# The second block's attention: where the mask is added, the sink is counted and the exponentials are scaled

## The diff under test

For the masked units the mask is added by a product of the identity with the mask table onto the 128 columns of the scores' bank, after the scores of both units of the pair. The buffer with the sink column goes: the maximum is taken from the bank, then the smaller of its negative and the negated sink is kept (128x1), the sink's exponential is a 128x1 operation of ScalarE, and VectorE adds it to the sum (128x1). This holds for all units of kind A, masked or not. The scaling of the exponentials by the reciprocal goes from VectorE to GpSimd, for all units of all kinds, 96 in the two layers.

```diff
@@ -1864,9 +1864,9 @@
                 self.order = order + [("fc2", 7)]
                 self.w2 = [("wout", l, j) for j in range(4)] + [(name, l, f, j) for name, f in self.order for j in range(2)]
                 self.buf2 = [work[:, WORK - CW * (i + 1):WORK - CW * i] for i in range(3)]
-                self.sc = [work[:, WORK - CW + 516 * i:WORK - CW + 516 * i + 516] for i in range(2)]
+                self.sinks = small[:, 40:44]
                 wk, at = area(scratch)
-                self.pr = [wk(516) for _ in range(4)]
+                self.pr = [wk(512) for _ in range(4)]
                 self.pT = [work[:, WORK - 3 * CW + 512 * i:WORK - 3 * CW + 512 * i + 512] for i in range(4)]
                 assert at[0] <= WORK - 3 * CW
                 self.s4 = [small[:, 16 + 4 * i:20 + 4 * i] for i in range(5)]
@@ -2026,6 +2026,11 @@
                 st.wait_ge(pool, "proj", "vB")
                 st.wait_ge(pool, "cos", "kB")
                 pool.tensor_copy(self.rows32(self.kC), bc(self.rows32(self.kr), 8)).then_inc(st.pool("shared keys"), 1)
+                st.wait_ge(pool, "shared keys")
+                for u in range(len(self.units)):
+                    n, p = self.heads(u)[2], self.pr[u % 4]
+                    st.wait_ge(pool, "rd", u)
+                    pool.tensor_scalar(p[:, 0:n], p[:, 0:n], self.s4[u % 5][:, 2:3], None, MUL).then_inc(st.pool("p", u), 1)
 
 
 
@@ -2100,6 +2105,8 @@
                 for i in range(len(self.units) // 2 + 2):
                     for u in self.pair(i):
                         self.pe_scores(pe, u)
+                    for u in self.pair(i):
+                        self.pe_mask(pe, u)
                     for ev in self.between[i][0:1]:
                         self.pe_late(pe, ev)
                     for u in self.pair(i - 1):
@@ -2158,7 +2165,18 @@
                     st.wait_ge(pe, "qrope", (h - 8) // 2 * 2)
                     st.wait_ge(pe, "evicted", ("uk", h - 8))
                     st.wait_ge(pe, "shared keys")
-                mms(pe, b[:, 0:n], [(lq, lk)]).then_inc(st.pe("scores", u), 1)
+                t = pe.matmul(b[:, 0:n], lq, lk, start=True, stop=True)
+                if not self.masked(u):
+                    t.then_inc(st.pe("scores", u), 1)
+
+            def masked(self, u):
+                return self.heads(u)[1] < 4 and self.heads(u)[0] < 2
+
+            def pe_mask(self, pe, u):
+                if self.masked(u):
+                    q, b = self.heads(u)[0], bank[self.ro.of["s", u][0]]
+                    m0 = 128 * (1 - q)
+                    pe.matmul(b[:, m0:m0 + 128], ident, con_(f"win{q}"), start=False, stop=True, skip_group_check=True).then_inc(self.st.pe("scores", u), 1)
 
             def pe_turn(self, pe, u):
                 st = self.st
@@ -2250,8 +2268,6 @@
                     for ev in self.between[i][0:1]:
                         self.act_late(act, ev)
                     for u in self.pair(i):
-                        self.act_rest(act, u)
-                    for u in self.pair(i):
                         self.act_exp(act, u)
                     for u in self.pair(i - 1):
                         n = self.heads(u)[2]
@@ -2280,13 +2296,6 @@
                     st.wait_ge(act, "uv", h)
                     act.activation(self.vC[:, h, :], bank[self.ro.of["uv", h][0]][:, :], ACT.Copy).then_inc(st.act("evicted", ("uv", h)), 1)
 
-            def act_rest(self, act, u):
-                st = self.st
-                q, h, n, k0 = self.heads(u)
-                if h < 4 and q < 2:
-                    st.wait_ge(act, "masked", u)
-                    act.activation(self.sc[self.kept(u)][:, 256:512], bank[self.ro.of["s", u][0]][:, 256:512], ACT.Copy).then_inc(st.act("evicted", ("s", u)), 1)
-
             def act_exp(self, act, u):
                 st = self.st
                 q, h, n, k0 = self.heads(u)
@@ -2296,18 +2305,9 @@
                 if u >= 4:
                     st.wait_ge(act, "turned", u - 4)
                 if h < 4:
-                    s = self.sc[self.kept(u)]
-                    act.activation(p[:, 0:n + 1], s[:, 0:n + 1], ACT.Exp, bias=nm, accum_out=den).then_inc(st.act("exp", u), 1)
-                else:
-                    act.activation(p[:, 0:n], bank[self.ro.of["s", u][0]][:, 0:n], ACT.Exp, bias=nm, accum_out=den).then_inc(st.act("exp", u), 1)
-                    st.at["evicted", ("s", u)] = st.at["exp", u]
-
-            def kept(self, i):
-                return sum(self.heads(j)[1] < 4 for j in range(i)) % 2
-
-            def kept_before(self, i):
-                had = [j for j in range(i) if self.heads(j)[1] < 4]
-                return had[-2] if len(had) > 1 else None
+                    act.activation(s4[:, 3:4], par_(f"sink{self.l}", h), ACT.Exp, bias=nm)
+                act.activation(p[:, 0:n], bank[self.ro.of["s", u][0]][:, 0:n], ACT.Exp, bias=nm, accum_out=den).then_inc(st.act("exp", u), 1)
+                st.at["evicted", ("s", u)] = st.at["exp", u]
 
             def scratch_free(self, eng):
                 st = self.st
@@ -2394,6 +2394,8 @@
             def dve(self, dve):
                 st, l = self.st, self.l
                 dve.tensor_scalar(small[:, 0:1], par_(f"qn{l}"), 0.125, None, MUL).then_inc(st.dve("gq"), 1)
+                dve.tensor_scalar(self.sinks, par_(f"sink{l}", 0, 4), -1.0, None, MUL).then_inc(st.dve("sinks"), 1)
+                st.wait_ge(dve, "sinks")
                 for ev in self.events:
                     if ev[0] == "proj":
                         if ev[3] == 1:
@@ -2416,13 +2418,13 @@
                         st.wait_ge(dve, "o", u)
                         dve.tensor_copy(HH[:, c, 128 * q:128 * q + 128], bank[self.ro.of["o", u][0]][:, 0:128]).then_inc(st.dve("evicted", ("o", u)), 1)
                     for u in self.pair(i):
-                        n = self.heads(u)[2]
-                        s4, p = self.s4[u % 5], self.pr[u % 4]
+                        s4 = self.s4[u % 5]
                         den, rd = s4[:, 1:2], s4[:, 2:3]
                         st.wait_ge(dve, "exp", u)
+                        if self.heads(u)[1] < 4:
+                            dve.tensor_tensor(den, den, s4[:, 3:4], ADD).then_inc(st.dve("den", u), 1)
+                            st.wait_ge(dve, "den", u)
                         dve.reciprocal(rd, den).then_inc(st.dve("rd", u), 1)
-                        st.wait_ge(dve, "rd", u)
-                        dve.tensor_scalar(p[:, 0:n], p[:, 0:n], rd, None, MUL).then_inc(st.dve("p", u), 1)
                     for ev in self.between[i][1:3]:
                         self.dve_late(dve, ev)
 
@@ -2452,19 +2454,9 @@
                 nm, b = self.s4[u % 5][:, 0:1], bank[self.ro.of["s", u][0]]
                 st.wait_ge(dve, "scores", u)
                 if h < 4:
-                    s = self.sc[self.kept(u)]
-                    if self.kept_before(u) is not None:
-                        st.wait_ge(dve, "exp", self.kept_before(u))
-                    if q < 2:
-                        m0, z0 = 128 * (1 - q), 128 * q
-                        dve.tensor_tensor(s[:, m0:m0 + 128], b[:, m0:m0 + 128], con_(f"win{q}"), ADD)
-                        dve.tensor_copy(s[:, z0:z0 + 128], b[:, z0:z0 + 128]).then_inc(st.dve("masked", u), 1)
-                    else:
-                        dve.tensor_copy(s[:, 0:n], b[:, 0:n]).then_inc(st.dve("evicted", ("s", u)), 1)
-                    dve.tensor_copy(s[:, n:n + 1], par_(f"sink{self.l}", h)).then_inc(st.dve("sink", u), 1)
-                    st.wait_ge(dve, "evicted", ("s", u))
-                    st.wait_ge(dve, "sink", u)
-                    dve.tensor_reduce(nm, s[:, 0:n + 1], AX.X, MAX, negate=True).then_inc(st.dve("most", u), 1)
+                    dve.tensor_reduce(nm, b[:, 0:n], AX.X, MAX, negate=True).then_inc(st.dve("least", u), 1)
+                    st.wait_ge(dve, "least", u)
+                    dve.tensor_tensor(nm, nm, self.sinks[:, h:h + 1], MIN).then_inc(st.dve("most", u), 1)
                 else:
                     dve.tensor_reduce(nm, b[:, 0:n], AX.X, MAX, negate=True).then_inc(st.dve("most", u), 1)
 
```

## The program it belongs to

```python
s_loc = jnp.einsum('bnqkgd,bnskd->bnkgqs', qb, kb).astype(F32) * scale
s_ctx = jnp.einsum('bnqkgd,bckd->bnkgqc', qb, k_ctx).astype(F32) * scale
...
valid = (jnp.abs(rel) <= WINDOW) & (k_pos[:, None, :] >= 0) & (k_pos[:, None, :] < n_tok)
s_loc = jnp.where(valid[None, :, None, None], s_loc, NEG_INF)
...
p = jax.nn.softmax(jnp.concatenate([s_loc, s_ctx, sink_logit], axis=-1), axis=-1).astype(v.dtype)
out = (jnp.einsum('bnkgqs,bnskd->bnqkgd', p[..., :n_loc], vb)
       + jnp.einsum('bnkgqc,bckd->bnqkgd', p[..., n_loc:n_loc + n_ctx], v_ctx))
```

## Where the time went without the edit

| | us |
|---|---|
| median of three runs (lowest, highest) | 1879.93 (1876.16, 1880.71) |
| the profiled execution's own time | 1876.45 |
| its span | 1874.7 |
| attention of layer 0, 922 to 1051 us: TensorE, VectorE, ScalarE busy | 116.02, 95.96, 80.23 of 129 |
| attention of layer 1, 1548 to 1627 us: TensorE, VectorE, ScalarE busy | 73.61, 60.58, 48.51 of 79 |
| GpSimd busy in both stretches | 0.00 |

### One profiled run, no edit

How to read it: one execution, slowest core, us unless ns; L and a number is a source line. 1 busy time by engine, 2 the same in 40 slices (tenths; PEclk the granted TensorE clock), 3 DMA queues, 4 the chain that set the end, 5 groups by cost and what they waited for, 6 DMA issues and landing times.

```text
span 1874.7 us, 22754 instructions
## 1 busy us (share of the span) xinstructions
PE 1715.9 (92%) x9160; PEld 1190.0 (63%) x9160; DVE 970.5 (52%) x1831; ACT 633.2 (34%) x1099; POOL 22.8 (1%) x22
## 2 busy tenths in 40 slices
PE   7999877998998779989988999999999899889998
PEld 6665623444676324447545678888888774678886
DVE  5882400003344000145577586888767957675555
ACT  2142211112222111123356545222223525655443
POOL 2000000000000000000000000000000100000000
PEclk8999988999999889999999989999999899999999
DMA  9988799999857999992100013445544130034540
GB/s 388 391 329 328 291 415 414 421 421 421 365 215 322 413 410 419 419 405 86 72 23 1 26 65 123 169 180 201 203 180 180 69 111 25 22 133 158 182 158 23
DMA packets 62900, 430.05 MB, mean 229 GB/s; under 512 B 6592, under 2 KB 10816, under 8 KB 10944
## 3 DMA queue, kind: packets, MB, share of 16 engines
q1 hardware_dynamic: 62784, 428.48, 57.1%
HBM read 427.40 MB, written 1.05 MB: 229 GB/s over the span
## 4 chain that ended last, share of the span: by engine, by line
PE 67%; DVE 13%; DMA 11%; ACT 6%; issue 2%; SPq 1%; POOL 0%; DVEq 0%; ACTq 0%; POOLq 0%
PE bank L292 14%; PE bank L1148 12%; PE bank L296 9%; PE bank L298 8%; PE bank L297 8%; DMA ring<-in_ws_dram 8%; DMA work<-in_ws_dram 3%; DVE ring_halves L2555 3%; PE bank L331 3%; ACT work_halves L2549 2%; DVE work L438 1%; PE bank L2168 1%; PE bank L2191 1%; PE bank L636 1%; PE bank L2663 1%
## 5 line engine op out<-in xcount | busy, mean ns | idle before, releaser
L296 PE MATMUL bank<-work_halves 128*128 128x512 f32 (+1 forms) x1088 | 393.3, 361 | 14.7 <-DVE HH_halves L3150 4.5
L298 PE MATMUL bank<-work_halves,ring_halves 128*128 128x512 f32 (+1 forms) x1088 | 386.8, 356 | 0.0
L297 PE MATMUL bank<-HH_halves,work_halves 128*128 128x512 f32 (+1 forms) x832 | 287.1, 345 | 0.0
L1148 PE MATMUL bank<-ring,work 128*32 128x512 f32 (+2 forms) x848 | 262.4, 650 | 18.3 <-DMA work<-in_ws_dram 10.8
L1148 PE MATMUL bank<-work 128*32 128x512 f32 (+2 forms) x688 | 226.2, 659 | 34.4 <-DMA ring<-in_ws_dram 23.6
L296 PEld LDWEIGHTS bank<-work_halves 128*128 128x128 f32 x1088 | 207.8, 191 | 48.9 <-DVE HH_halves L2971 4.2
L298 PEld LDWEIGHTS bank<-work_halves,ring_halves 128*128 128x128 f32 x1088 | 207.6, 191 | 28.4
L2555 DVE TENSOR_TENSOR ring_halves<-ring,work_halves 128x2048 fp32r<-128x2048 f32 x72 | 163.6, 2288 | 48.0 <-ACT work_halves L2549 48.0
L297 PEld LDWEIGHTS bank<-HH_halves,work_halves 128*128 128x128 f32 x832 | 160.0, 192 | 19.7 <-issue 1.4
L1426 DVE TENSOR_TENSOR work<-work,bank 128x512 f32<-128x512 f32 x14 | 9.6, 688 | 299.5 <-PE bank L1148 299.5
L1148 PEld LDWEIGHTS bank<-work 128*32 128x32 f32 (+2 forms) x688 | 64.2, 138 | 129.8 <-issue 127.3
(11 more groups left out here) (380 smaller groups left out, 2517.0 us busy)
## 6 DMA issues: line engine op xcount, KB each, us to landing
ring<-in_ws_dram SPq DMA_DIRECT2D x280, 1024.0 KB, 9.9
work<-in_ws_dram SPq DMA_DIRECT2D x124, 1024.0 KB, 17.8
con<-in_con_dram SPq DMA_DIRECT2D x1, 1177.0 KB, 29.6
XX<-in_xT_dram SPq DMA_DIRECT2D x1, 1024.0 KB, 9.8
XX<-in_cT_dram SPq DMA_DIRECT2D x1, 1024.0 KB, 20.2
out_dram<-XX SPq DMA_DIRECT2D x1, 512.0 KB, 3.6
out_dram<-XX SPq DMA_DIRECT2D x2, 256.0 KB, 2.5
par<-in_par_dram SPq DMA_DIRECT2D x1, 338.0 KB, 3.0
```

Source lines behind the costliest of these rows:

```text
L296: pe.matmul(out, l[0], r[0], start=start, stop=False)
L297: pe.matmul(out, l[0], r[1], start=False, stop=False)
L298: return pe.matmul(out, l[1], r[0], start=False, stop=stop)
L1148: m = pe.matmul(b[c, :], left[:, k, c], ring_of(self.w[i])[:, 512 * k:512 * k + 512], start=first and k == 0, stop=last and k == 3, skip_g ...
```

## A guess before measuring

The prediction took nearly full TensorE as the attention's bound, its idle time limiting the gain. Its sum was 11 - 2.4 - 4, about 5 us saved: 1875 us, range 1862 to 1891.

## Measured

The edit cost 3.2% of the run time.

The kernel after takes 1937.99 us (median of four runs, 1937.74 to 1943.31) against 1880.32 for the kernel before (median of four as well): a ratio of 1.0318, 95% interval 1.0301 to 1.0335. The change made the kernel 58 us slower.

A forecast was written before the change was run, and what follows sets the result against it.

The forecast's parts named there:

- one scaling with its hand-over: A 128x512 scaling on GpSimd, absent from the trace, estimated at 0.7 us with the hand-over for one input.
- the wait of one turn for one late scaling: In the first layer's sixteen short-scored pairs, two GpSimd scalings in a row come 0.2 to 0.3 us late: 4 us.
- a slow GpSimd: Rival: 1 us or more per scaling, short-scored pairs wait 16 us in all, ending near 1887 us; slower given 0.28.
- the scaling hidden: GpSimd's scaling costs no time where scores take twice as long or a projection stands between.
- the distance from the copy to the turn: VectorE copies at 34.61, scales from 35.01, TensorE turns at 35.64; scores between take 1.13 us: a tight path.
- 11 us gross: Gain in attention before prices: 3 us first-layer masked pairs, 3 second-layer, 5 VectorE's relief elsewhere; about 11 us.
- the mask's products: Sixteen products added to full TensorE, 0.15 us each from transposes: 2.4 us in all, perhaps double.
- VectorE's relief: Outside the masked pairs, VectorE no longer scales, 0.49 us per scaling, two per pair: 5 us gained.
- 6 less 2.4: Masked pairs losing their VectorE and ScalarE chain, 3 us in each layer, against 2.4 us of mask products on TensorE.

## Afterwards

### Why the prediction was wrong

The kernel was forecast 5 us faster, at 1875 us, and came out at 1937.99, outside the range and on the other side.

**The main cause.** The scaling on GpSimd takes 1.61 us on average for one head of 128 queries with 512 scores (a unit; two are a pair), and it stands in a closed ring. VectorE's list has the copy of an output ahead of the next reciprocals; that output comes from the product with the values, which stands in TensorE's list behind the turn (transpose) of the pair that is being scaled. So where nothing else is longer, a pair passes in series through two scalings (3.1 us), a turn, the values' product, copy and reciprocal: 4.96 us for a pair of 512 scores. The two attentions together took 57 us longer than before, layer 0 36.7 and layer 1 20.2. Three runs show it. With the scaling alone moved to GpSimd the kernel takes 1938.65 us (one run), and with the mask alone changed 1876.82, beside 1878.06 for the kernel before on that chip. With nothing changed in the kernel after but the reciprocals taken ahead of the copy, it takes 1888.63 us: the loss falls from 57.7 to 10.6 us, each against the kernel before measured beside it. So 47 of the 58 us went when the ring was opened, with GpSimd's work unchanged.

Two things lie inside the loss of 58 us, and no run separates them. TensorE spent more of its time at the lower clock: with the same products it was busy 212.8 us in the two attentions, against 195.3 with the mask alone, so up to 17 us may be that. And three times the second scaling of a pair fell due while VectorE was in a 128x2048 operation; these pairs took 4.66, 4.66 and 3.94 us where other pairs of their sizes took 3.10, 3.10 and 1.82: about 5 us.

**The step that failed first: the size of a term.** I put one scaling with its hand-over at 0.7 us, between two rows of GpSimd: a copy (0.88 ns per column) and an operation on two operands (741 ns for 256 columns, 2.9 per column; I called it a sum, by the code it is a difference). The scaling is 347 ns for 16 columns, 937 for 256 and 1565 for 512 in the runs with 16 columns and with the reciprocals first, so about 0.31 us plus 2.45 ns per column. The copy, on which the estimate leaned, was no guide: it works on 32 partitions and multiplies by nothing. The 2.9 ns per column of the other row would have given 1.48 us for 512 columns, close to what was measured. The trace of before also held a third row that the estimate left out, a product of two 128x256 f32 operands that takes 1215 ns, 4.7 per column. The slowest row was the safe bound here; I leaned on the fastest.

The GPSIMD Engine Reference of the Trainium skill, section "Engine selection", puts one-input element-wise work on GpSimd at roughly line rate. The runs here do not bear that out for this operation: 2.45 ns per column, where VectorE's scaling takes 0.52 (487 ns for 512 and 353 for 256).

**The step that failed second: the mechanism.** I reckoned with the wait of one turn for one late scaling, in the sixteen short-scored pairs of layer 0 alone, about 1 us per pair and 16 us in all for a slow GpSimd, and priced that way at 1887 us. Where the scores take twice as long I had the scaling hidden; layer 1, where all units have 512 scores, lost 20.2 us. I saw that the scaling follows the copy, and took only the distance from the copy to the turn (1.03 us). I did not follow the chain on: a late turn delays the next values' product, that delays the next copy, and this the next reciprocal, so the lateness is not made up by the next pair but repeated. Before, the same ring existed; VectorE's 0.49 us per scaling fitted beside the next scores (1.13 us), and TensorE stayed full (idle 0.68 of 28 us). The 1887 us that I gave for a slow GpSimd is close to the 1888.63 us with the ring opened, where TensorE waits 10.1 us for GpSimd in layer 0. That nearness is in part luck: 1888.63 lies 22 us above the run that scales 16 columns only, not 16, and it is not what the change itself did.

**What held.** I put the gain at 11 us gross and the mask's products at 2.4 us, so 8.6 us with the scaling hidden. With the scaling cut to 16 columns, so that VectorE's relief and the mask's part remain, the kernel took 1866.54 us in one run, 11.5 below the kernel before. The size held, the shares did not. The mask alone gave 1.2 us, within the uncertainty of the runs (ratio 0.9995, 0.9982 to 1.0007), where I had 6 less 2.4: its products take 0.71 us per pair of TensorE, more than twice the 0.30 that I took from the transposes (5.7 us in all; I had allowed for double 2.4), and the first maximum waits for them. So most of the 11.5 us came from VectorE no longer scaling, for which I had 5. That run scales 16 columns and leaves out the rest, so its time is a bound.

Not tried: the reciprocals first with the scaling left on VectorE, so that what the new order is worth by itself is not known (TensorE was idle 19.6 us in the two attentions of the kernel before, which leaves it little to win); giving GpSimd only one unit of a pair; or cutting the waits in the short-scored pairs another way. How the 10.6 us that are left with the reciprocals first divide between GpSimd's waits and the rest of the order of the lists is read from one trace, not shown by a run of its own.

### What to carry to other kernels

Before moving an operation to another engine, close the ring: follow from its output through every in-order list until you come back to its input, and add up what then runs in series. An engine that is busy half the time (135 of 272 us here) can set the pace of all others; its busy share did not show that, the chain of waits did. And price an operation on GpSimd from a row of the same operation and type; where there is none, take the slowest row per column, or measure a single one.

### What the runs showed that I had not expected

- GpSimd's scaling by a value per partition costs 347 ns for 128x16, 937 for 128x256 and 1565 for 128x512, f32 (means of the kernels above): 2.7 and 3.2 times VectorE's 353 and 487 ns for the last two, while its copy of 32x4096 ran at 0.88 ns per column.
- Two operations on GpSimd with two operands of the same 128x256 shape differ: a product into f32 takes 1212 ns and a difference into fp32r 743, in the same kernel. Operation and type of output differ together, so no run here shows which it is.
- A hand-over from VectorE to GpSimd and on to TensorE, 96 times in two attentions, cost little when the operation itself was short: TensorE waited 1.9 us for GpSimd, and the kernel took 1866.54 us against 1878.06 before.
- After waits of a few us the granted clock of TensorE fell to 0.54 for 3.7 us, and a values' product took 1.98 us instead of 1.09. In the attention of layer 0 the granted clock was 0.93, where before it was 0.99.
- A scaling on GpSimd that falls due while VectorE is in its 128x2048 operation on two operands (2.29 us) ends late. In the kernel after this meets the second scaling of three pairs, and they take 4.66, 4.66 and 3.94 us; other pairs of the same sizes take 3.10 and 1.82. With the scaling alone moved it meets four, which take 3.94 to 5.09 us. A scaling that was already under way when the operation began is not longer (the pair from 1036.86 takes 3.10, the operation begins at 1039.17). One of the three:

```profile
1647.91 4.66 POOL L2033 TENSOR_SCALAR work<-work,small 128x512 f32<-128x512 f32 x2 [2.30 <-DVE small L2427]
...
1648.85 2.29 DVE L2547 TENSOR_TENSOR ring_halves<-ring,work_halves 128x2048 fp32r<-128x2048 f32 x1 [0.97 <-ACT work_halves L2541]
```
